# Sixty-four unused bytes between the high and the low weights in a two-layer trunk step

## The edit

The unused buffer ahead of the moving operands shrinks from 48 to 32 columns, and an unused buffer of 16 columns (64 bytes in each partition) is put between `w_hi` and `w_lo`. With it `w_lo` and all that is allocated up to `lead` lie 64 bytes further on; `raw`, `w_hi` and all that is allocated behind `lead` stay where they were.

```diff
-LEAD_COLUMNS = 48
+LEAD_COLUMNS = 32
+BETWEEN_COLUMNS = 16
...
         raw = sb("raw", [P, RAW, CHUNKS, SLABW])
         w_hi = sb("w_hi", [P, SPLIT, CHUNKS, SLABW], F32R)
+        between = sb("between", [P, BETWEEN_COLUMNS])
         w_lo = sb("w_lo", [P, SPLIT, CHUNKS, SLABW], F32R)
         x = sb("x", [P, KD, NT])
         const = sb("const", [P, NCONST])
```

## The program it belongs to

```python
def _conv_ffn(h, w_up, conv_w, conv_b, w_down):
    u = _dwconv(h @ w_up, conv_w, conv_b)
    g, up = jnp.split(u, 2, axis=-1)
    return (jax.nn.silu(g) * up) @ w_down
# per layer l
mod = silu(cvec) @ w_mod[l] + b_mod[l]          # shifts, scales, gates
h = _modulate(x, norm1_g[l], mod[0], mod[1])    # rms norm, scale, shift
# even: differential attention || grouped-query attention, from h @ even_w_in
# odd:  bidirectional mLSTM || latent attention,           from h @ odd_w_in
x = x + mod[2] * (concat(a, b) @ w_out)
h = _modulate(x, norm2_g[l], mod[3], mod[4])
x = x + mod[5] * _conv_ffn(h, w_up, conv_w, conv_b, w_down)
```

## The kernel as it stood

| what | before |
|---|---|
| time, median of 3 | 2821.86 us (2817.51 to 2824.31) |
| the profiled execution's own time | 2829.14 us |
| span of the profiled execution | 2827.4 us |
| granted TensorE clock over the span | 0.957 |
| TensorE busy (matmuls) | 2624.0 us, 93% |
| TensorE weight loads busy | 2381.4 us, 84% |
| VectorE busy | 1488.0 us, 53% |
| ScalarE busy | 1301.6 us, 46% |
| HBM, mean | 214 GB/s |

### One profiled run, no edit

How to read it: one execution, slowest core, us unless ns; L and a number is a source line. 1 busy time by engine, 2 the same in 40 slices (tenths; PEclk the granted TensorE clock), 3 DMA queues, 4 the chain that set the end, 5 groups by cost and what they waited for, 6 DMA issues and landing times. The chain is left out here.

```text
span 2827.4 us, 52589 instructions
## 1 busy us (share of the span) xinstructions
PE 2624.0 (93%) x20898; PEld 2381.4 (84%) x20898; DVE 1488.0 (53%) x1964; ACT 1301.6 (46%) x1776; POOL 10.3 (0%) x19
## 2 busy tenths in 40 slices
PE   6799998879999999999989998578989999999998
PEld 1488987768888888899978898466889999999998
DVE  1334454554554555477755444433655655557676
ACT  1443443354443444465555343223365555556553
POOL 0000000000000000000000000000000000000000
PEclk9999999989999999999999997677999999999999
DMA  9786655658887888865538761112445555555553
GB/s 390 289 323 235 204 207 179 234 209 307 308 321 281 306 305 305 304 219 199 188 127 314 292 219 59 50 60 82 157 158 188 184 186 186 184 185 188 174 191 111
DMA packets 170352, 608.43 MB, mean 215 GB/s; under 512 B 18697, under 2 KB 25481, under 8 KB 169929
## 3 DMA queue, kind: packets, MB, share of 16 engines
q1 hardware_dynamic: 168984, 600.50, 60.1%
q10 hardware_dynamic: 512, 2.97, 0.3%
q0 software_dynamic: 688, 2.62, 0.2%
HBM read 601.38 MB, written 4.63 MB: 214 GB/s over the span
## 5 line engine op out<-in xcount | busy, mean ns | idle before, releaser
L467 DVE TENSOR_TENSOR w_lo<-raw,w_hi 128x1024 fp32r<-128x1024 f32 x756 | 924.5, 1225 | 1069.4 <-ACT w_hi L460 1066.2
L460 ACT ACTIVATE w_hi<-raw 128x1024 fp32r<-128x1024 f32 x756 | 798.7, 1058 | 1081.9 <-PE banks L594 838.1
L592 PE MATMUL banks<-xs_ffn,w_hi 128*128 128x256 f32 x4224 | 1193.2, 282 | 17.4 <-DVE xs_ffn L746 17.4
L593 PE MATMUL banks<-xs_ffn,w_hi 128*128 128x256 f32 x4224 | 1183.5, 280 | 0.0
L594 PE MATMUL banks<-xs_ffn,w_lo 128*128 128x256 f32 x4224 | 1179.2, 279 | 0.0
L592 PEld LDWEIGHTS banks<-xs_ffn,w_hi 128*128 128x128 f32 x4224 | 796.6, 189 | 56.0 <-issue 46.0
L593 PEld LDWEIGHTS banks<-xs_ffn,w_hi 128*128 128x128 f32 x4224 | 797.4, 189 | 0.0
L594 PEld LDWEIGHTS banks<-xs_ffn,w_lo 128*128 128x128 f32 x4224 | 797.0, 189 | 0.0
L555 PE MATMUL banks<-raw,cond 128*32 128x512 f32 x1536 | 235.7, 617 | 37.5 <-PEq L624 17.6
L592 PE MATMUL banks<-xs_even,w_hi 128*128 128x256 f32 x832 | 244.9, 294 | 16.1 <-DVE xs_even L746 7.9
L593 PE MATMUL banks<-xs_even,w_hi 128*128 128x256 f32 x832 | 235.7, 283 | 0.0
(11 more groups left out here) (289 smaller groups left out, 2115.5 us busy)
## 6 DMA issues: line engine op xcount, KB each, us to landing
raw<-in_w_mod SPq DMA_DIRECT2D x384, 512.0 KB, 6.6
raw<-in_ffn_w_up SPq DMA_DIRECT2D x352, 512.0 KB, 3.5
raw<-in_ffn_w_down SPq DMA_DIRECT2D x176, 512.0 KB, 4.1
raw<-in_even_w_in SPq DMA_DIRECT2D x72, 512.0 KB, 4.2
raw<-in_odd_w_in SPq DMA_DIRECT2D x64, 512.0 KB, 6.7
raw<-in_even_w_out SPq DMA_DIRECT2D x32, 512.0 KB, 5.1
raw<-in_odd_w_out SPq DMA_DIRECT2D x32, 512.0 KB, 3.7
raw<-in_odd_w_tail SPq DMA_DIRECT2D x8, 448.0 KB, 3.7
```

The costliest lines, as they stand in the source:

```text
L460: act.activation(w_hi[:, o % SPLIT], raw[:, s % RAW], ACT.Copy).then_inc(hi_done.sem, 1)
L467: dve.tensor_tensor(w_lo[:, o % SPLIT], raw[:, s % RAW], w_hi[:, o % SPLIT].bitcast(F32), ALU.subtract).then_inc(lo_done.sem, 1)
L592: pe.matmul(made, hi, x_hi, start=start and not second, stop=False, skip_group_check=second)
L593: pe.matmul(made, hi, x_lo, start=False, stop=False, skip_group_check=second)
```

## Measured

Change in run time: +0.53%.

| what | before | after |
|---|---|---|
| time, median of 4 | 2822.88 us (2817.51 to 2824.31) | 2837.14 us (2836.57 to 2839.65) |
| the profiled execution's own time | 2829.14 us | 2836.57 us |
| span of the profiled execution | 2827.4 us | 2834.8 us |

The ratio is 1.0053, with a 95% interval of 1.0038 to 1.0068: the change makes the kernel about half a per cent slower.

What follows compares the result with a forecast made beforehand. The prediction took TensorE to bound the kernel wherever the change acts and expected no effect of the new addresses: 2821.86 + 0 us, about 2821 us, with a range of 2806 to 2838 us.

Steps and rivals of the forecast that it cites:

- TensorE bounds the kernel where the change acts: Feed-forward stretch, 2110 to 2710 us: TensorE busy all 600 us at clock 1.00, 5102 matmuls, 117.6 ns from start to start.
- The change can act only by addresses: Low weights' load and the DVE subtraction writing them: no instruction added or removed, low weights and tiles behind move 64 bytes.
- The matmul starts show no effect of addresses: Matmul starts at present addresses: stretches with different moving tiles agree within about 1 per cent, so no change, 0 us.
- The small difference between 117 and 118 ns: Steps with xs_out against xs_ffn: 1 ns over 12,672 feed-forward matmuls, at most 13 us back, not tied to low weights' address.
- The strongest way to the other side: Low weights' load meets the previous matmul's moving reads: about 6,000 products 2.5 ns later, 15 us, 2837 us; slower given 0.26.

Runs made afterwards that it cites:

- the repetition: The changed kernel measured and traced once more with no edit: 2836.82 us against 2824.52 us of the kernel before on the same chip, ratio 1.0042.

## Review

### Why the prediction was wrong

The main cause: where the low weights lie in memory relative to the high weights and the moving operands sets the pace of TensorE, and moving the low weights by 64 bytes took a group of three matmuls (high by high, high by low, low by high) from 350.0 to 353.3 ns in stretches where TensorE never waits. The kernel went from 2822.88 to 2837.14 us. With the same other tiles moved but the low weights left in place, the group took 350.0 ns, though that kernel's time, 2832.06 us, was still 5.1 us above the kernel before on the same chip, which its trace does not explain. With every buffer moved by 64 bytes and all distances kept, the group took 350.0 ns in the first feed-forward part and the kernel 2825.67 us, within 0.2 per cent of the kernel before. The first feed-forward part ran at 350.0 ns in all four traces with the old relative placement, and both parts ran at 353.3 ns in both traces of the changed kernel.

Which of the distances counts is not settled. The changed kernel moved the low weights away from the high weights and towards the moving operands, and a move of one buffer always changes two of the three distances. Three kernels, each keeping one distance of before, were all slower: 353.3 ns with that from the high weights to the moving operands kept, 355.0 ns with that between the two weights, 360.0 ns with that from the low weights to the moving operands.

How far each point of the prediction went:

- *TensorE bounds the kernel where the change acts*: right in the stretches compared, where it is busy without a gap. It does not bound the kernel in all the stretches that the change reaches: between about 590 and 1200 us it waits for loads too.
- *The change can act only by addresses, on the load of the low weights or on the subtraction that writes them*: right as to addresses, and the subtraction is out: 1225 ns before and after. Its writes, and those of ScalarE, are not what slows TensorE: in the second feed-forward part of the changed kernel the 219 groups during which neither wrote weights took 353.4 ns on average, and the 1106 during which one of them wrote all the time 353.3 ns.
- *The matmul starts show no effect of addresses, since stretches with different moving tiles agree within one per cent, so the change costs nothing*: this is the step that failed. The moving tiles compared are allocated behind one another with only multiples of 1024 bytes between them (their sizes say so), so that each stands at the same offset within 1024 bytes. Up to such multiples all the stretches show one and the same distance from the weights, and their agreement says nothing of a distance that differs by 64 bytes. One per cent is also the size of the whole effect: 3.3 ns of 350.0 ns. With high and low weights moved by 64 bytes it was 355.0 ns, and with the moving operands and low weights moved 360.0 ns.
- *The small difference between 117 and 118 ns is at most 13 us to be won back, and not tied to the low weights*: misread. It was not the tile but two paces, 116.7 and 117.8 ns a matmul. A second trace of the unchanged kernel had the second feed-forward part at 116.7 ns, and that part is where the first trace had 117.8 ns. Only that part's 2112 groups were slow, so that 7 us and not 13 could come back. In hindsight two paces with the same instructions said that something other than the instructions sets the pace, though not that it was the placement.
- *The strongest way to the other side: the load of the low weights meets the moving reads, about 6,000 products start 2.5 ns later, 2837 us*: the time came out (2837.14 us), in part by luck. The group lost 3.3 ns and not 2.5, and not all of its sum reached the time, as shown below. Nor is it the low-weight product that starts later. Averaged over some 620 groups between 1220 and 1440 us, the step from the high-by-low to the low-by-high product went from 116.3 to 115.8 ns; the step before it went from 116.7 to 118.3 ns and the step behind it from 117.0 to 119.2 ns. The load of the low weights is thus not shown to be what costs the time, and the starts alone do not say which read waits.

The size of the loss can be set beside the larger ones. About 5,950 groups (5,952 from the counts 4224, 832, 640 and 256 of the four projections' moving tiles) at 3.3 ns would be 19.8 us if TensorE's pace ruled everywhere. The larger changes lost less than their full sum too: 5.0 ns a group, with both weights moved, cost 23.5 us (2850.43 less 2826.92), and 10.0 ns a group, with low weights and moving operands moved, 46.9 us (2873.85 less 2826.92), 4.7 us for each ns in both. At that rate 3.3 ns are 15.7 us. Measured were 14.3 us and, in the repetition, 12.3 us, with intervals that reach to 19 and to 15.5 us. Whether anything is missing to 15.7 us is open. The pair of traces before and after differs by only 7.4 us in span, as the second feed-forward part ran at 353.3 ns for three in both.

The Trainium skill, "TensorE: Matmul & The Clock Gate", section "Step-by-step: what each phase is for", says that TensorE has two independent read ports to the on-chip memory, one for the streaming operand and one for the weight load, so that loading the next weights takes no bandwidth from the running matmul. By that rule alone relative placement would be worth nothing. Measured here, the pace at a granted clock of 1.00 went from 350.0 to 360.0 ns for three matmuls by nothing but where weights and moving operands lie relative to each other; that it is these two reads that meet was not shown.

Open: which of the overlapping reads meet, and after what distance the pattern repeats. A kernel with the moving operands alone moved wasn't tried, nor steps other than 64 bytes.

### What to carry to other kernels

In a stretch where matmuls and weight loads run back to back, the relative placement of stationary and moving operands is a tuning parameter worth up to 1.7 per cent here, and an unused buffer or a reordered allocation can change it silently. A trace in which all operands keep one distance cannot rule such an effect out, however even its pace. Compare the matmul count of a stretch in which TensorE is always busy rather than the total: a count of 860 against 852 showed the change of pace, where the times of single executions overlapped with other effects.

### What was not expected of the hardware

- 64 bytes of relative placement are worth 3.3, 5.0 or 10.0 ns in a group of three matmuls of 256 columns, depending on which buffers move; moving all by 64 bytes is worth nothing (350.0 ns, in the first feed-forward part).
- With the same addresses the second feed-forward part ran at 350.0 ns for three in one trace and at 353.3 ns in another, and kept its pace to its end, some 750 us. With the changed placement 353.3 ns was seen in both traces and both feed-forward parts. What sets the pace when such a part begins was not tested.
- The two paces of 353.3 ns are not the same rhythm. In the second feed-forward part the steps to the high-by-low, to the low-by-high and to the next high-by-high product are 118.3, 119.2 and 115.8 ns in the slow trace of the kernel before, and 118.3, 115.8 and 119.2 ns in the changed kernel.
